# A three-slot weight ring and reordered token turns at the group boundaries of a state-space scan

### What is the reference?

```python
def ssd_scan(xs, dt, A, bm, cm, h0):
    def step(h, inp):
        x_i, dt_i, b_i, c_i = inp
        acs = jnp.cumsum(dt_i * A, axis=1)
        seg = jnp.where(tril, acs[:, :, None] - acs[:, None, :], -jnp.inf)
        wts = jnp.einsum('btgn,bsgn->btsg', c_i, b_i)[..., None] * jnp.exp(seg) * dt_i[:, None]
        y = (jnp.einsum('btsgr,bsgrp->btgrp', wts, x_i)
             + jnp.einsum('btgn,bgrpn->btgrp', c_i, h) * jnp.exp(acs)[..., None])
        to_end = jnp.exp(acs[:, -1:] - acs) * dt_i
        h = (h * jnp.exp(acs[:, -1])[..., None, None]
             + jnp.einsum('bsgn,bsgr,bsgrp->bgrpn', b_i, to_end, x_i))
        return h, y
    ...

def ssd_mixer(...):
    # x, B, C = silu(conv(h @ w_in)); forward and backward scans, then
    y = yf + _rev(yb) + d_skip * xs
    y = y * jax.nn.silu(z)
    return rms_norm(y, norm_g) @ w_out, hf, hb
```

### What was edited?

- The ring's thin stream gets three slots instead of four, and the rounded parts three instead of two.
- The first four token tiles of a group turn in banks 4, 5, 6, 7 before the state product, where two turned in banks 6 and 7; the first state product moves ahead of the projection's first tile. Waits move with the banks. The adaLN products of the scan write bank 7 instead of 5.
- ScalarE rounds the x chunk of group g+2 between the copies of the second and third token tile of group g+1, where it did so in the last chunk step of group g. VectorE makes the rest of that chunk within step 0 of the next group, after the first scaling, where it did so ahead of that group's memset.

```diff
--- before.py
+++ after.py
@@ -66,7 +66,7 @@
 CW = 256
 CHUNK = KD * CW
 RING = 6
-NARROW = 4
+NARROW = 3
 NEG = -1e30
 
 
@@ -93,7 +93,7 @@
 ADA_ROUTE = [14, 22]
 ADA_NORM = 16
 ADA_SSD = {g: 17 + g for g in range(5)}
-ADA_BANK = {0: 3, 1: 2, 2: 3, 3: 2, 16: 1, 7: 5, 12: 5, 14: 0, 15: 0, 22: 0, 23: 0, **{b: 5 for b in range(17, 22)}}
+ADA_BANK = {0: 3, 1: 2, 2: 3, 3: 2, 16: 1, 7: 5, 12: 5, 14: 0, 15: 0, 22: 0, 23: 0, **{b: 7 for b in range(17, 22)}}
 
 
 def expert_plan(l):
@@ -792,7 +792,7 @@
         PE_ACC = [0, NE // EB * KD]
         TILES = 7
         AFTER = (2, 4, 6, 7)
-        TOKEN_BANK = (6, 7, 6, 7, 6, 7)
+        TOKEN_BANK = (4, 5, 6, 7, 6, 7)
         MSETS = ((XSET, CSET), (XSET,))
 
         cact = col("cvec", 0, 32 * KD).rearrange("p (k x) -> p k x", k=KD)
@@ -1765,16 +1765,11 @@
                     if i >= 2:
                         pe.wait_ge(s.gp_pre, GP_PRE + TILES * g + AFTER[i - 2])
                     elif g:
-                        if i == 0 and part == 0:
-                            pe.wait_ge(s.gp_pre, GP_PRE + TILES * g)
-                        if i == 1:
-                            pe.wait_ge(s.str_out, NT * g)
+                        pe.wait_ge(s.str_out, NT * g if i else NT * g - 4)
                         if i == 1 and g - 1 in ADA_SSD:
                             pe.wait_ge(s.ada_copied, ADA_SSD[g - 1] + 1)
                     elif i == 1:
                         pe.wait_ge(s.ada_copied, ADA_NORM + 1)
-                if i == 0 and part == 1 and g - 1 in ADA_SSD:
-                    pe.wait_ge(s.ada_row, ADA_SSD[g - 1] + 1)
                 m = i % 2
                 c0, nn, _ = (XSET, CSET)[part]
                 if part == 0 or i < 3:
@@ -1784,11 +1779,15 @@
 
             def ssd_tokens(g, ts_):
 
+
                 for t in ts_:
                     if t == 0:
+                        pe.wait_ge(s.gp_act, GP_ACT + TILES * g + 6)
+                    if t == 2:
                         pe.wait_ge(s.gp_pre, GP_PRE + TILES * (g + 1))
-                        pe.wait_ge(s.gp_act, GP_ACT + TILES * g + 6)
-                    if t >= 2:
+                    if t == 3 and g in ADA_SSD:
+                        pe.wait_ge(s.ada_row, ADA_SSD[g] + 1)
+                    if t >= 4:
                         pe.wait_ge(s.str_out, NT * g + t - 1)
                     c = slice(t * P, (t + 1) * P)
                     bank = TOKEN_BANK[t]
@@ -1844,17 +1843,15 @@
                     ssd_tile(0, i, 1)
                     if i == 0:
                         ssd_scalars()
-                pe.wait_ge(s.gp_pre, GP_PRE + TILES)
                 ada_products(ADA_SSD[0])
-                ssd_tokens(0, range(2))
+                ssd_tokens(0, range(4))
                 for g in range(SG):
                     def fill(i, part):
                         if g + 1 < SG:
                             ssd_tile(g + 1, i, part)
 
+                    ssd_states(g, 0)
                     fill(0, 0)
-                    ssd_tokens(g, range(2, 4))
-                    ssd_states(g, 0)
                     ssd_tokens(g, range(4, NT))
                     ssd_states(g, 1)
                     ssd_scores(g, 2)
@@ -1872,10 +1869,9 @@
                             ssd_states(g, st)
                         fill(st - 2, 1)
                     if g + 1 in ADA_SSD:
-                        pe.wait_ge(s.gp_pre, GP_PRE + TILES * (g + 2))
                         ada_products(ADA_SSD[g + 1])
                     if g + 1 < SG:
-                        ssd_tokens(g + 1, range(2))
+                        ssd_tokens(g + 1, range(4))
 
             def take_halves(item):
                 assert PLAN[state.n] == item
@@ -2574,8 +2570,6 @@
                 for g in range(SG):
                     for st in range(2, 6):
                         ssd_decays(g, st)
-                        if st == 5 and g + 2 < SG:
-                            chunk_lead(("sx", g + 2))
                         if g + 1 < SG:
                             if st in (3, 4):
                                 ssd_silu(g + 1, st - 3)
@@ -2587,8 +2581,11 @@
                         if g + 1 in ADA_SSD:
                             ada_row(ADA_SSD[g + 1])
                         ssd_tokens(g + 1, range(2))
+                        if g + 2 < SG:
+                            chunk_lead(("sx", g + 2))
+                        ssd_tokens(g + 1, range(2, 4))
                         ssd_silu(g + 1, 3)
-                        ssd_tokens(g + 1, range(2, NT))
+                        ssd_tokens(g + 1, range(4, NT))
 
             def ssd_out():
                 for n in range(2):
@@ -3373,6 +3370,8 @@
                 if st < 5:
                     for d in range(2):
                         v.do(dve.tensor_tensor(s_xe[d], xt[d], over(s_te[:, tile[d], hs[d]]), ALU.mult), s.s_xend)
+                if st == 0 and g + 1 < SG:
+                    chunk_rest(("sx", g + 1))
                 if st >= 3 and g + 1 < SG:
                     ssd_conv(g + 1, st - 3)
                 if st >= 2:
@@ -3398,7 +3397,6 @@
                         v.settle()
                         ssd_spread(0)
                 ssd_own(0)
-                chunk_rest(("sx", 1))
                 for g in range(SG):
                     v.settle()
                     v.do(dve.memset(s_h, 0.0))
@@ -3416,8 +3414,6 @@
                     if g + 1 < SG:
                         ssd_conv(g + 1, 3)
                         ssd_own(g + 1)
-                    if g + 2 < SG:
-                        chunk_rest(("sx", g + 2))
 
             def split(whole, high, low, sem):
 
```

### What does the profiler show before the change?

One profiled execution on the slowest core, in us unless ns is written; L12 is line 12 of the kernel. 1 busy time (PEld: TensorE's weight loads), 2 busy tenths in 40 slices (PEclk: granted clock), 3 DMA queues, 4 the chain that ended last, 5 costly groups with the idle time before them and its releaser, 6 DMA issues.

```text
span 4131.5 us, 50603 instructions
## 1 busy us (share of the span) xinstructions
PE 3788.0 (92%) x21228; PEld 2328.2 (56%) x21228; DVE 1836.7 (44%) x2915; ACT 942.2 (23%) x1862; POOL 354.9 (9%) x929
## 2 busy tenths in 40 slices
PE   7989999998999998999988988888698998998999
PEld 4578656865534443777766762222255433446777
DVE  3656456654012221588885530111326467415443
ACT  3421133123111011456564121000115100100000
POOL 0033002301000000000000000000040157000000
PEclk8989999998999999799999989999898999999999
DMA  5241131312598896212111429999721112231331
GB/s 199 84 127 47 51 132 56 119 63 83 224 384 337 337 369 245 100 57 82 52 41 41 133 93 381 421 421 421 270 78 41 34 50 57 75 102 51 102 102 51
DMA packets 278564, 631.29 MB, mean 153 GB/s; under 512 B 63553, under 2 KB 205377, under 8 KB 219457
## 3 DMA queue, kind: packets, MB, share of 16 engines
q1 hardware_dynamic: 275712, 627.40, 41.2%
q10 hardware_dynamic: 2624, 0.66, 0.1%
HBM read 611.75 MB, written 16.25 MB: 152 GB/s over the span
## 4 chain that ended last, share of the span: by engine, by line
PE 67%; DMA 11%; DVE 10%; ACT 3%; POOL 3%; SPq 3%; issue 3%; ACTq 0%; DVEq 0%
PE ps L1894 11%; PE ps L1595 11%; PE ps L1238 6%; PE ps L1945 5%; PE ps L1601 4%; DMA arena<-moe_w_down 4%; DMA arena<-moe_w_gate 2%; PE ps L1502 2%; PE ps L2118 2%; PE ps L1480 2%; PE ps L1753 2%; PE ps L1748 2%; PE ps L1744 2%; DMA arena<-moe_w_up 2%; DVE arena L3488 2%
## 5 line engine op out<-in xcount | busy, mean ns | idle before, releaser
L1595 PE MATMUL ps<-arena 128*64 128x512 f32 x3072 | 709.4, 601 | 79.3 <-DMA arena<-moe_w_down 23.0
L1595 PEld LDWEIGHTS ps<-arena 128*64 128x64 f32 x3072 | 207.4, 137 | 529.4 <-issue 385.2
L3225 DVE SCALAR_TENSOR_TENSOR arena<-arena,ps 128x512 f32<-128x512 f32 (+1 forms) x48 | 30.2, 656 | 525.1 <-PE ps L1595 525.1
L1238 PE MATMUL ps<-arena 128*128 128x512 f32 (+1 forms) x768 | 253.9, 489 | 3.5 <-DVE g_rows L2882 2.1
L1945 PE MATMUL ps<-arena 128*128 128x512 f32 x512 | 229.6, 605 | 5.0 <-DVE arena L3488 4.3
L3488 DVE TENSOR_TENSOR arena<-arena,ps 128x512 f32<-128x512 f32 x86 | 58.4, 687 | 372.4 <-ACT arena L2769 143.6
L1748 PE MATMUL ps<-h_first,w_rest 128*128 128x512 f32 (+1 forms) x576 | 208.9, 379 | 0.6 <-DVE arena L3384 0.5
L1238 PEld LDWEIGHTS ps<-arena 128*128 128x128 f32 x768 | 145.9, 191 | 105.8 <-issue 93.6
L3233 DVE TENSOR_TENSOR m_yx_rest<-ps,m_yx_lead 64x512 fp32r<-64x512 f32 x64 | 44.1, 689 | 363.0 <-ACT m_yc_lead L2484 205.6
L1744 PE MATMUL ps<-h_second,w_rest 128*128 128x512 f32 (+1 forms) x576 | 196.1, 355 | 0.4 <-DVE h_second L3291 0.4
L2484 ACT ACTIVATE m_yx_lead<-ps 64x512 fp32r<-64x512 f32 x64 | 37.8, 591 | 662.3 <-PE ps L1595 661.5
(11 more groups left out here) (496 smaller groups left out, 6990.6 us busy)
## 6 DMA issues: line engine op xcount, KB each, us to landing
arena<-moe_w_gate SPq DMA_DIRECT2D x128, 1024.0 KB, 9.3
arena<-moe_w_up SPq DMA_DIRECT2D x128, 1024.0 KB, 10.7
arena<-moe_w_down SPq DMA_DIRECT2D x128, 1024.0 KB, 11.8
arena<-ada_w SPq DMA_DIRECT2D x48, 1024.0 KB, 5.0
arena<-ffn_w_gate_up SPq DMA_DIRECT2D x22, 1024.0 KB, 5.0
arena<-gdn_w_in SPq DMA_DIRECT2D x16, 1024.0 KB, 8.9
arena<-w_in SPq DMA_DIRECT2D x30, 512.0 KB, 3.8
arena<-ssd_w_x SPq DMA_DIRECT2D x8, 1024.0 KB, 4.8
```

The source lines that it names most:

```text
L1238: mm = pe.matmul(ps[:, 2 * (i % 2) + j, 0:nn], state.w[:, k, m * P:(m + 1) * P], hT[:, k, c0:c0 + nn], start=(k == 0), stop=(k == KD - 1))
L1595: mm = pe.matmul(ps[CAPX * h:CAPX * h + CAPX, bank, :], x[:, 0:CAPX], w[:, 512 * h:512 * h + 512], **flags)
```

### What were the times without the change?

| | |
|---|---|
| time, median of 3 runs | 4128.64 us (4128.2 to 4133.22) |
| the profiled execution: its own time, its span | 4133.22 us, 4131.5 us |
| TensorE / VectorE / ScalarE busy over the span | 92% / 44% / 23% |
| 1983 to 2041 us (one scan group): TensorE / VectorE / ScalarE busy | 53.47 / 49.93 / 35.43 of 58 us, granted clock 1.00 |
| TensorE's waits from 1745 to 2180 us, largest | 9.5 us (9 times) for the scaling L3375; 8.8 us (15) for the state update L3391; 5.9 us (5) for L3370; 5.3 us (3) for the activation L2542 |
| loads of ssd_w_x | 1,024 KB each, landed 4.8 us after issue (median of 8) |

### What did the forecast say?

TensorE was taken to set the pace, a scan group taking about 58.1 us. Turns 2.5, first group 4.3 and first output weight 4.2 summed to +11 us, giving 4139.5 us, range 4124 to 4150.

### Faster or slower?

Slower: a run takes 0.56% more time than it did.

The changed kernel takes 4151.98 us (median of 5 runs, 4147.64 to 4155.33) against 4128.64 us (5 runs, 4124.22 to 4133.22): a ratio of 1.0056, 95% interval 1.0044 to 1.0068. It is slower by about 23 us, twice the 11 us forecast.

The account below looks back on a forecast made before the run.

Parts of the forecast that it names:

- The turns: From one scan group to the next: second state product at about 1993.3 against 1992.92, +0.4 us, at six turns +2.5 us.
- The first group: Scan stage's first group: x chunk load issued at 1747.9 instead of 1734, the product at 1760.34 moves by about 4.3 us.
- The first output weight: After the gate stage: its load goes out near 2303.4 instead of 2290.68, first output product about +4.2 us.
- The strongest way to the other side: Scan stage and late loads: 2 us less at each of seven turns, both loads hidden, about 4116 us; chance of faster 0.13.

### Why was the prediction wrong?

The change made the kernel slower, as forecast, but by 23 us (4151.98 against 4128.64 us, ratio 1.0056, interval 1.0044 to 1.0068) and not by 11. The main cause is two waits that the change puts on TensorE: one for weights that the three-slot ring loads late, one for VectorE ahead of the first state product of a group, and TensorE's clock, which fell to its lower level behind them. Of the 21.2 us that the trace lost in this stage, 9.2 lie at the six turns from one scan group to the next, 4.2 of them the clock, 8.0 in the first group and 3.3 at the first output weight. With the four slots put back the ratio fell to 1.0023 (1.0009 to 1.0036); with the order of the kernel before put back as well it was 1.0006 (0.9994 to 1.0017). So ring and order together carry nearly all of it by the times. The last two intervals overlap, so the order's own share is the traces' (six turns lost 9.4 us with the new order and 1.9 with the old); what the token turns in four banks cost by themselves cannot be told from zero by the times.

- **The turns, forecast 0.4 us each and 2.5 us in all: mis-sized, 9.2 us.** The forecast had the mechanism: the projection waits until the first state product is done, that product waits for VectorE's scaling, and the wait that vanishes later gives only part of it back. At three turns this cost 0.65 to 0.85 us, about twice the estimate. At the other three it cost 2.2 to 2.5 us: behind an idle time of 1.95 to 2.13 us TensorE's granted clock was at its lower level (1.2 GHz) for 3.41 us, and the projection's first 16 matmuls took 5.2 us from the first start to the last instead of 3.6. The forecast took every duration from a stretch in which the clock was 1.00 throughout and did not ask whether a new idle gap would keep it there. With eight matmuls of no use put into the gap the clock stayed at 1.00 and all six turns cost 0.7 to 1.0 us, 5.0 us together.
- The Trainium skill, page "TensorE: Matmul & The Clock Gate", section "HAM oscillation — how this bites in real kernels", describes a kernel whose TensorE waits for DMA between bursts, so that each burst starts at the low clock. The waits there last about 3 to 5 us; the trace agrees in kind, with shorter waits, 1.95 to 2.13 us for VectorE, and only at every second turn.
- **The first group, forecast 4.3 us: mis-sized, 8.0 us.** The load of the second x chunk, 1 MB of weights, was issued where the forecast had it, at the end of the first group's last tile. It took 6.4 us to land, not the 4.8 us of the median before; a B/C chunk and an adaLN chunk were issued within 2 us of it, where before it had left 14 us ahead of them. That these two slowed it is likely but was not tested. ScalarE waited 4.82 us at the rounding, TensorE 5.92 us for the row copy behind it, and the projection that followed ran at the lower clock, its first 16 matmuls taking 5.5 us from the first start to the last instead of 3.5. The 1.6 us of landing and the 1.9 us of clock make up most of the 3.7 us missed. With four slots this loss was 2.1 us.
- The Trainium skill says in "TensorE: Matmul & The Clock Gate", section "Architectural detail: the array is 16× 32×32, not 1× 128×128", that the queues of ScalarE and VectorE are strictly first in, first out. The 4.82 us in which ScalarE did nothing while a row copy stood ready behind the rounding agree with it.
- **The first output weight, forecast 4.2 us: 3.3 us, right in cause and near in size.** It shares its slot with the last gate chunk once the gate chunks go round three slots, so its load starts when that chunk is done; VectorE waited 3.21 us for it and TensorE's wait grew from 2.48 to 5.78 us. With four slots the wait was 2.48 us again.
- **The strongest way to the other side**, a tighter order that hides the loads and saves 2 us at each turn, did not come. With the four slots, the order of the kernel before and four banks for the token turns there was no saving either: the six turns lost 1.9 us together.

What stays open: the traces place 9.2 us of the ring's cost, the times give about 14 us with intervals that allow 6 to 21. Why the clock fell at just every second turn was not tried; with four slots it was the other three turns. With four slots and the old order it also fell in the sixth and the seventh group, behind waits of 1.01 and 0.59 us at which the kernel before had kept 1.00. So the new waits are not the only place where the clock can fall, and with one profile of each kernel the traces cannot say how often it falls there.

### What carries over to other kernels?

Before moving a product ahead of independent work, look up when its operand is ready: here the projection had covered VectorE's scaling, and putting the state product first turned that cover into 1.95 us of idle TensorE. A new gap on TensorE is to be charged with the clock as well as with its length; a few matmuls of no use in the gap, short enough to end before the wait does, show which part is the clock. When a ring loses a slot, walk each load to the last user of its new slot, at the edges of the stage above all: the turns had slack for the later loads, while the first group and the first weight of the next stage had none.

### What did the runs show of the hardware that had not been expected?

In the changed kernel six turns have an idle time of 1.95 to 2.13 us on TensorE, and every second one was followed by a granted clock of 0.50 for 3.41 us, beginning 1.3 to 1.5 us after the engine had started again. With four slots and the old order it also came behind waits of 1.01 and 0.59 us, in two groups, for 3.41 and 6.83 us. A matmul of 128x128 float32 with its own weights took 0.22 us, so that 16 of them filled 3.6 us. Three 1 MB loads issued within 2 us landed 6.4, 7.9 and 9.5 us after issue, where the same x chunk landed in 4.7 us in the kernel before.
